# Down-projection weights by way of two relay buffers and a GpSimd copy, in an expert-choice mixture

### What is the reference?

```python
def expert_choice(h, w_router, w_gate, w_up, w_down):
    B, T, D = h.shape
    C = EC_FACTOR * T // N_EXPERTS
    aff = jax.nn.softmax(jnp.einsum('btd,de->bte', h, w_router).astype(jnp.float32), axis=-1)
    gsel, idx = lax.top_k(aff.transpose(0, 2, 1), C)
    xs = jax.vmap(lambda hb, ib: hb[ib])(h, idx)
    hid = jax.nn.silu(jnp.einsum('becd,edf->becf', xs, w_gate)) * jnp.einsum('becd,edf->becf', xs, w_up)
    ye = jnp.einsum('becf,efd->becd', hid, w_down) * gsel[..., None].astype(h.dtype)
    return jax.vmap(lambda yb, ib: jnp.zeros((T, D), yb.dtype).at[ib.reshape(-1)].add(yb.reshape(-1, D)))(ye, idx)
```

### What was edited?

The down units of experts 1 to 15 are no longer loaded into the ring. SyncE loads them into two relay buffers, one in the space of the queries and keys (dead in the loop), one in the activations of the output projection (dead once it is done); GpSimd copies each into its ring slot when the unit before it there has been used. The loads of expert 1's down units are issued ahead of the loop; in the loop the down units of expert e + 1 are issued behind the gate and up units of expert e, each once GpSimd has copied the relay's last content. Small buffers that lay in the two spaces move to other dead tiles. In the diff, `down_ready` counts 16 for the direct load of expert 0 and one for each copy.

```diff
-        picked = qk_flat[0:CAP, 0:D]
-        added = qk_flat[0:CAP, 2 * D:3 * D]
...
+        relay = [qk_flat[:, 0:UNIT], mix_flat[:, D:D + UNIT]]
+        picked, added = x_tile[0:CAP, 0, :], x_tile[0:CAP, 1, :]
...
+            def first_down_unit(l, half):
+                sp.dma_start(ring[:, UNIT_SLOTS[l][4 + half], :].rearrange("p (k n) -> p k n", k=KD // 2),
+                             expert_src(l, 0, 4 + half)).then_inc(down_ready[half].sem, 16)
+
+            def relay_unit(l, e, half):
+                sp.dma_start(relay[half].rearrange("p (k n) -> p k n", k=KD // 2), expert_src(l, e, 4 + half))\
+                  .then_inc(relay_loaded[half].sem, 16)
...
-                for i in range(6):
+                for i in range(4):
                     if i < 2:
                         sp.wait_ge(*mod_rows_done.at(l, units - 1 + i))
                     elif i == 2:
                         sp.wait_ge(*pv_done.at(l, ATT))
                         sp.wait_ge(*gates_transposed.at(l, 2))
-                    elif i == 4:
-                        sp.wait_ge(*out_lo_used.at(l, 1))
-                    elif i == 5:
-                        sp.wait_ge(*out_done.at(l, TILES))
                     expert_unit(l, 0, i)
-                with sp.Fori(1, EXPERTS) as e:
-                    for i in range(6):
-
+                relay_unit(l, 1, 0)
+                sp.wait_ge(*out_lo_used.at(l, 1))
+                first_down_unit(l, 0)
+                sp.wait_ge(*out_done.at(l, TILES))
+                first_down_unit(l, 1)
+                relay_unit(l, 1, 1)
+
+                def gate_up_units(e):
+                    for i in range(4):
                         sp.wait_ge(*expert_used.at(l, e * 6 + (i - 5)))
                         expert_unit(l, e, i)
+
+                with sp.Fori(1, EXPERTS - 1) as e:
+                    gate_up_units(e)
+                    for half in range(2):
+                        sp.wait_ge(*down_ready[half].at(l, e + 16))
+                        relay_unit(l, e + 1, half)
+                gate_up_units(EXPERTS - 1)
...
-                        pe.wait_ge(*expert_loaded[4 + half].at(l, e + 1))
+                        pe.wait_ge(*down_ready[half].at(l, e + 16))
...
                     if e + 2 <= EXPERTS:
                         gather(e + 2)
+                    if e + 1 < EXPERTS:
+                        for half in range(2):
+                            pool.wait_ge(*relay_loaded[half].at(l, e + 1))
+                            pool.wait_ge(*expert_used.at(l, e * 6 + 5 + half))
+                            nc.gpsimd.tensor_copy(ring[:, UNIT_SLOTS[l][4 + half], :], relay[half])\
+                                .then_inc(down_ready[half].sem, 1)
```

More of the change, by code:

```diff
@@ L111, in build @@
         hid = mix_flat[:, 0:KD * CAP].rearrange("p (k n) -> p k n", k=KD)
-        silu_g = mix_flat[:, KD * CAP:2 * KD * CAP].rearrange("p (b n) -> p b n", b=2)
-        result_t = mix_flat[:, 2 * KD * CAP:3 * KD * CAP].rearrange("p (k n) -> p k n", k=KD)
+        relay = [qk_flat[:, 0:UNIT], mix_flat[:, D:D + UNIT]]
         x_tile = sb("x_tile", [P, 2, D])
+        picked, added = x_tile[0:CAP, 0, :], x_tile[0:CAP, 1, :]
         x_norm = sb("x_norm", [P, D])
@@ L129, in build @@
         o_tok = sb("o_tok", [P, 2, H, VD])
+        silu_g = conv_tmp[:, :, :].rearrange("p b n -> p (b n)")[:, 0:KD * CAP].rearrange("p (b n) -> p b n", b=2)
+        result_t = o_tok[:, :, :, :].rearrange("p b h n -> p (b h n)")[:, 0:KD * CAP].rearrange("p (k n) -> p k n", k=KD)
         o_sq = conv_tmp[:, 1, 0:BANK].rearrange("p (h n) -> p h n", h=H)
@@ L200, in build @@
         out_loaded = [signal(f"out_loaded{b}", 1, 16) for b in range(2)]
-        expert_loaded = [signal(f"expert_loaded{i}", EXPERTS, 16) for i in range(6)]
+        expert_loaded = [signal(f"expert_loaded{i}", EXPERTS, 16) for i in range(4)]
+        down_ready = [signal(f"down_ready{h}", 16 + EXPERTS - 1) for h in range(2)]
         expert_used = signal("expert_used", 6 * EXPERTS)
+        relay_loaded = [signal(f"relay_loaded{h}", EXPERTS - 1, 16) for h in range(2)]
         mod_rows_done = signal("mod_rows_done", len(MOD_LIST[0]))
@@ L1474, in _ @@
                 pool.wait_ge(*unit_stored.at(l, TILES))
+                pool.wait_ge(*residual_written[0].at(l, 3))
+                pool.wait_ge(*residual_written[1].at(l, 2))
                 gather(0)
@@ L1481, in _ @@
                 gather(1)
-                pool.wait_ge(*residual_written[1].at(l, 2))
                 for e in range(EXPERTS):
```

### What does the profiler show before the change?

The page is one execution under the profiler, slowest core; times in us unless marked ns, Lnnn a source line. Parts: engine busy times, 40 slices in busy tenths (PEclk is TensorE's granted clock), DMA queues, the critical chain, the costliest instruction groups (busy, mean ns, idle before and its releaser), DMA issues.

```text
span 1992.8 us, 60447 instructions
## 1 busy us (share of the span) xinstructions
PE 1717.5 (86%) x28403; PEld 1360.0 (68%) x28403; DVE 631.3 (32%) x1055; ACT 324.6 (16%) x672; POOL 129.5 (6%) x157
## 2 busy tenths in 40 slices
PE   4999978986998989898849998889599989898983
PEld 2555446446998889888825554655389988888983
DVE  2399267143111101010126983832511101111111
ACT  2100055120110101010030003532101100000011
POOL 3000000000000000000000000001000000000001
PEclk8999989997999999999979998989699999999997
DMA  9246540344999999999931553104399999999995
GB/s 346 88 169 222 200 159 1 148 158 181 372 396 391 396 390 399 388 398 389 394 136 43 181 200 115 44 15 178 137 355 389 399 388 399 388 399 388 399 388 209
DMA packets 154440, 534.72 MB, mean 268 GB/s; under 512 B 5937, under 2 KB 6354, under 8 KB 154386
## 3 DMA queue, kind: packets, MB, share of 16 engines
q1 hardware_dynamic: 138880, 482.37, 62.9%
q0 software_dynamic: 12320, 42.47, 7.3%
q10 hardware_dynamic: 3186, 9.12, 1.2%
HBM read 509.30 MB, written 24.64 MB: 268 GB/s over the span
## 4 chain that ended last, share of the span: by engine, by line
PE 53%; DMA 34%; DVE 7%; SPq 2%; issue 2%; ACT 2%; POOL 0%; DVEq 0%; POOLq 0%; ACTq 0%
DMA weight_ring<-in_w_gate_dram 28%; PE ps L734 14%; PE ps L504 14%; PE ps L646 7%; PE ps L751 5%; PE ps L541 3%; DMA weight_ring<-in_w_down_dram 3%; PE ps L447 2%; DVE neg_m L1193 2%; SPq L355 2%; DMA weight_ring<-in_w_mod_dram 1%; PE ps L603 1%; DVE weight_ring L1229 1%; PE ps L666 1%; PE ps L589 1%
## 5 line engine op out<-in xcount | busy, mean ns | idle before, releaser
L734 PE MATMUL ps<-v_sb,weight_ring 128*64 128x80 f32 x16384 | 609.9, 238 | 81.2 <-DMA weight_ring<-in_w_gate_dram 62.8
L734 PEld LDWEIGHTS ps<-v_sb,weight_ring 128*64 128x64 f32 x16384 | 596.1, 141 | 98.1 <-DMA weight_ring<-in_w_gate_dram 66.5
L751 PE MATMUL ps<-mix,weight_ring 128*64 128x80 f32 x8192 | 294.0, 233 | 8.2 <-issue 4.2
L751 PEld LDWEIGHTS ps<-mix,weight_ring 128*64 128x64 f32 x8192 | 286.3, 137 | 15.2 <-issue 10.7
L504 PE MATMUL ps<-mix,weight_ring 128*128 128x128 f32 (+1 forms) x1024 | 281.1, 435 | 4.6 <-DVE mix L1084 4.6
L504 PEld LDWEIGHTS ps<-mix,weight_ring 128*128 128x128 f32 x1024 | 155.6, 191 | 139.4 <-issue 134.2
L1355 DVE TENSOR_TENSOR mix<-mix,ps 128x320 f32<-128x320 f32 x64 | 28.3, 484 | 646.7 <-PE ps L734 646.7
L1113 DVE SCALAR_TENSOR_TENSOR weight_ring<-u_gate,conv_cols,weight_ring 128x655 f32<-128x655 f32 x240 | 195.3, 895 | 0.0
L646 PE MATMUL ps<-weight_ring,mix 128*128 128x512 f32 x320 | 143.0, 603 | 1.6 <-issue 1.6
L1362 DVE SCALAR_TENSOR_TENSOR qk<-ps,gsel,gate 80x1024 f32<-80x1024 f32 x32 | 41.0, 1280 | 285.1 <-PE ps L764 285.1
L978 ACT ACTIVATE mix<-ps 128x320 f32<-128x320 f32 x64 | 24.5, 435 | 543.1 <-PE ps L734 543.1
(11 more groups left out here) (179 smaller groups left out, 1173.3 us busy)
## 6 DMA issues: line engine op xcount, KB each, us to landing
weight_ring<-in_w_gate_dram SPq DMA_DIRECT2D x64, 2048.0 KB, 24.0
weight_ring<-in_w_up_dram SPq DMA_DIRECT2D x64, 2048.0 KB
weight_ring<-in_w_down_dram SPq DMA_DIRECT2D x64, 2048.0 KB, 26.7
weight_ring<-in_w_mod_dram SPq DMA_DIRECT2D x24, 2048.0 KB, 8.1
weight_ring<-in_w_in_dram SPq DMA_DIRECT2D x10, 2048.0 KB, 13.4
weight_ring<-in_w_out_dram SPq DMA_DIRECT2D x4, 2048.0 KB, 9.8
x_res<-x_tile POOLq DMA_DIRECT2D x10, 512.0 KB, 3.3
x_unit<-x_norm ACTq DMA_DIRECT2D x10, 512.0 KB, 2.7
```

Source lines behind the costliest of these rows:

```text
L734: last = nc.tensor.matmul(ps[c * HALF:(c + 1) * HALF, 2 * (i % 2) + f // BLK, f % BLK * CAP:(f % BLK + 1) * CAP], w[:, kk, o:o + HALF], pi ...
L751: last = nc.tensor.matmul(ps[c * HALF:(c + 1) * HALF, 4 + d // BLK, d % BLK * CAP:(d % BLK + 1) * CAP], w[:, kk, o:o + HALF], hid[:, k, :] ...
```

### How fast was the old version?

| | |
|---|---|
| median of 3 runs | 1995.23 us |
| the profiled execution: time, span | 1994.58 us, 1992.8 us |
| TensorE busy | 1717.5 us (86%) |
| VectorE, ScalarE, GpSimd busy | 631.3, 324.6, 129.5 us |
| mean DMA rate over the span | 268 GB/s (534.72 MB moved) |
| chain that ended last | PE 53%, DMA 34%, VectorE 7% |
| DMA of gate weights in that chain | 28% |

### Faster or slower?

Run time went up by 0.70%.

The changed kernel takes 2009.32 us, the median of 6 runs (2006.55 to 2011.14), against 1994.74 us for the kernel before (6 runs, 1990.18 to 1998.77). The ratio is 1.0070, with a 95% interval from 1.0056 to 1.0083. So it is about 14.6 us slower. The profiled execution has a span of 2009.0 us, 16.2 us more than the 1992.8 us of before.

The account below looks back on a forecast made before the run. The prediction took the expert loop to be bound by the weight stream. Its terms, 13 us lost in each of two layers less 5 us at the layer boundary, gave 21 us over 1995, so 2016 us, range 2000 to 2030.

Parts of the forecast that it names:

- Preloading two units buys nothing in the loop: Expert loop: 88 units to load before the last one either way, so two more buffers save nothing there.
- The DMA rests from 499 to 512 us in layer 0: Start of the expert loop: expert 2's relay load waits for GpSimd's copy of expert 1's down unit, 13 us.
- about 507.5: Behind expert 0: its end at 502.9 us, then VectorE, scatter, gather and waits lead to about 507.5 us.
- 4 to 6 were allowed: GpSimd's 4096-column copy: 9 us at the 128-column rate, estimated at 4 to 6 us as much is start.
- 13 us lost in each layer, never won back: Expert loop of each layer: the DMA's rest costs 13 us, kept since the loop ends on the stream.
- Later copies end about 8 us before the stream runs dry: Expert loop after the first copies: later copies end about 8 us before the stream runs dry.
- Some 5 us given back at the layer boundary: Layer boundary: next layer's first weights come ahead of the x loads, which took 11.03 us; some 5 us, once.
- No term for the copies beside the stream: Expert loop: the sum 13 + 13 - 5 holds no cost for GpSimd's copies running beside the weight stream.

### Why was the prediction right, and where it missed?

The kernel became 14.6 us slower. The main cause is the wait of a relay load for GpSimd's copy, in the first pass of each loop. The copy stood behind expert 0's scatter and the next gather, so SyncE issued nothing from 491.08 to 512.61 us and the weight stream, which bounds the loop, moved 66 GB/s instead of 335 from 500 to 515 us. In the first 50 us of the loop 4.2 MB were missing, 10.7 us at 393 GB/s, and about as much in layer 1. Two runs show that it is this wait and not the copying. With the copies behind experts 0 and 1, and only these, made ahead of the scatter, as soon as their ring slots are used, the kernel took 1995.27 us, a ratio of 1.0000 (0.9984 to 1.0015) to the kernel before. With 60 copies of the same size but the kernel before's direct loads, it took 1995.59 us, a ratio of 1.0001.

Point by point:

- **Preloading two units buys nothing in the loop: right.** Two more buffers had looked like two loads of 5.4 us less in each loop. The argument was that the last unit of the stream changes from a second down half to a fourth gate/up unit, with 88 units ahead of it in the loop either way. With every copy made early the loops took 526.6 and 524.3 us against 525.0 and 523.8 before.
- **The DMA rests from 499 to 512 us in layer 0, as a relay load waits for a copy behind scatter and gather: right in place and cause.** The stream fell to 225 GB/s at 498 to 500 us, nothing moved from 502 to 508, and the first relay load was issued at 512.61; only scatter and gather were issued in between, and at 514 to 516 the rate was 295 GB/s again. That the end fits so well is partly luck: the first copy started at 508.82 us instead of about 507.5, and took 3.6 us where 4 to 6 were allowed. The Trainium skill, page "GPSIMD Engine Reference", section "3.1 Elementwise — side-by-side cycle accounting", puts a loop body of at most two operations at 1.03 cycles per element, and its section "1. Specifications" the clock at 1.2 GHz; that gives an estimate of 3.5 us for 4096 columns, and the trace agrees with 3.60.
- **13 us lost in each layer, never won back: the term that was mis-sized.** The bytes say 10.7 us in layer 0, since the kernel before didn't run its stream at the full 392 GB/s there either (335 from 500 to 515 us). The step "never won back" failed in part: 2.5 us of it in layer 0 and 2.0 us in layer 1 came back, as the later stretches ran 1 to 6 GB/s faster than before. The loops were longer by 7.3 and 11.2 us. What made the later stretches faster is not shown. Of the 2.4 us by which the second loop lost more than its missing bytes (8.8 us net), 1.5 us lie ahead of them: its first load was issued 7.66 us after the loop's first matmul instead of 6.20, at a granted clock of 0.52 instead of 0.77 over the first 6.2 us. The relay isn't needed for that: with the direct loads and as many copies the same stretch had 0.54, and the load came after 7.56 us. The other 0.9 us is within what these sums hold to.
- **Later copies end about 8 us before the stream runs dry: right in mid-loop, and near the start only because of the first hole.** In mid-loop a relay load was issued at 741.95 us, and TensorE could start on the last unit ahead of it in the queue at 750.23, so 8.3 us were to spare. Near the start they were not: copying early behind expert 0 alone gave 2001.15 us; the stream then ran dry behind expert 1, at 240 GB/s from 536 to 542 us, until the next relay load at 542.09 us. In the first passes TensorE is not yet waiting for weights (it was busy for 31.97 of 32 us from 532 to 564 us in the kernel before), so each load is issued only when TensorE frees its slot, and few loads are queued. With the first copies late and all others early the kernel took 2012.25 us (ratio 1.0078, 1.0047 to 1.0109, against 1.0070 for the change): no cost of the other copies shows in the changed kernel.
- **Some 5 us given back at the layer boundary, as the next layer's first weights come ahead of the loads of x: right, 4.1 us.** The loads of x took 7.97 us instead of 11.03. Holding the next layer's first weights back until they met these loads again lengthened the boundary from 33.4 to 39.0 us and the loads to 13.35 us.
- **No term for the copies beside the stream: right.** The Trainium skill, page "SBUF — State Buffer", section "SBUF: two separate sides", has engine and DMA accesses on separate ports; the trace agrees, with 392 GB/s in mid-loop beside 9.57 us of copying in 32 us, in the run with the copies and the direct loads.

Added up, 21 us were forecast, 2016 us. Measured on the spans it is 7.3 + 11.2 - 4.1 and 1.8 us outside these stretches, 16.2 us; the medians differ by 14.6 us.

### What carries over to other kernels?

Before counting what a deeper buffer saves, count the units that stand in the loop ahead of the last one, and the work behind it; when a stream bounds the loop, moving units from the loop to its front is only worth something if that count falls. A staging copy ties the next load to an instruction of the copying engine, so put it at the point where its target becomes free, ahead of waits for results. Look at the first passes apart from the steady state: there few loads are queued, and closing one hole may uncover the next.

### What did the runs show of the hardware?

216 us of GpSimd copies, 3.6 us for each 128x4096 float32 tile, ran beside a weight stream of 392 GB/s and a TensorE busy for nine tenths of the time, and the kernel's time changed by a factor of 1.0001 (0.9987 to 1.0015).
